# Attention scores on keys stored per head beside zeros, another element order in a head's closing product, and a pooled branch parked in DRAM

### What is the reference?

```python
# BATCH 8, SEQ 2048, D_MODEL 1024, 24 heads of 64 in 3 groups of 8,
# (window, dilation) = (128,1), (512,4), (2048,16); POOL_WINDOWS (2, 4, 8, 16)
h = rms_norm(x, norm_mix_pre)
u_pool, q, k, v, g_pool, g_attn = split(h @ w_in)      # 512 | 1536 | 1536 | 1536 | 1024 | 1024
y_pool = pool_mixer(u_pool, w_pool_grp, pool_scale) @ w_pool_br
q, k = apply_rope(q), apply_rope(k)                     # per head of 64
for each head group:                                    # 64 dilated steps each side + self
    s = (q . k over 64 channels) * 64 ** -0.5, masked to the window
    o = softmax(s) @ v,  lse = log of the softmax's denominator
o_attn = sum over the 3 groups of softmax(lse) * o      # per head slot: 8 slots of 64
y_attn = o_attn @ w_attn_br
mix = (sigmoid(g_pool) * y_pool + sigmoid(g_attn) * y_attn) @ w_out
x = x + rms_norm(mix, norm_mix_post)
f = (silu(h2 @ w_ffn_gate) * (h2 @ w_ffn_up)) @ w_ffn_down    # h2 = rms_norm(x, norm_ffn_pre)
x = x + rms_norm(f, norm_ffn_post)
```

### Which lines change?

- Keys: each slot has two key tiles now, one per head. Each holds its head's 64 rows and, on the other 64 partitions, zeros, which GpSimd writes once per slot (`kzero`). A score matmul takes all 128 rows of keys and queries. The eviction of a projected key becomes two, of 64 partitions each.
- `emit_norm`: its Ln writes the denominators in another element order, and its product walks the output `oattnT` with a step of 4 elements innermost where it was 16.
- The slots of q and k grow from 2048 to 3072 words. To make room `mixedT` shares space with slots 2 and 3: it is written to DRAM behind the pooled branch and read back near the end of the attention (three quarters at group 148, the last at 156). Several constants and rings move, and `Wu` now shares space with the weight buffers of q and k slots 2 and 3, which are loaded once `Wu` has been read.
- The second units of weights in the attention are due two groups earlier (6 to 4, 14 to 12).

```diff
--- before.py
+++ after.py
@@ -144,6 +144,7 @@
     c_icnt = din("c_icnt", (128, 1536))
     c_mask = din("c_mask", (128, 2560))
     y = nc.dram_tensor("y", [S, D], F32, kind="ExternalOutput").ap()
+    mx_dram = nc.dram_tensor("mx_dram", [128, 8192], BF16, kind="Internal").ap()
     dbg_out = {}
     if dbg:
         for name, shape in dbg.items():
@@ -229,13 +230,13 @@
         onesb = smbf[:, 640:704]
         psc = f32v(O_SM + 352, 4)
         stat = f32v(O_SM + 360, 128)
-        O_V = A + 8192
-        O_QK = A + 20480
+        O_V = A + 4096
+        O_QK = A + 16384
         O_WR = A + 28672
         O_WV = A + 32768
         O_CS = A + 34816
         oattnT = bfv(A, 4096).rearrange("p (j t) -> p j t", j=4)
-        mixedT = bfv(A + 4096, 4096).rearrange("p (g t) -> p g t", g=4)
+        mixedT = bfv(O_QK + 6144, 4096).rearrange("p (g t) -> p g t", g=4)
 
         stat_i = [0]
 
@@ -259,10 +260,10 @@
             return st[:, 2:3], r
 
         g0 = f32v(O_C1, 1024)
-        Wu = bfv(O_QK + 2048, 2048).rearrange("p (c f) -> p c f", c=8)
-        band = bfv(O_QK + 4096, 2304).rearrange("p (g v e t) -> p g v e t", g=4, v=3, e=3)
-        icnt = f32v(O_QK + 6400, 1536).rearrange("p (g v t) -> p g v t", g=4, v=3)
-        wgrp = bfv(O_QK + 7936, 256).rearrange("p (g d) -> p g d", g=4)
+        Wu = bfv(O_WR + 2048, 2048).rearrange("p (c f) -> p c f", c=8)
+        band = bfv(O_QK + 3072, 2304).rearrange("p (g v e t) -> p g v e t", g=4, v=3, e=3)
+        icnt = f32v(O_QK + 10240, 1536).rearrange("p (g v t) -> p g v t", g=4, v=3)
+        wgrp = bfv(O_QK + 5376, 256).rearrange("p (g d) -> p g d", g=4)
         DMA("pool", "c0", smbf, c_bf, writes=("smbf",))
         DMA("pool", "c0", band.rearrange("p g v e t -> p (g v e t)"), c_band, writes=("C1b",))
         tk.retoken("c0", ("smbf", "C1b"))
@@ -272,7 +273,7 @@
 
         def late_consts2():
             DMA("sp", "c1", psc, pscale, writes=("psc",))
-            DMA("sp", "c1", f32v(O_QK + 6400, 1536), c_icnt, writes=("C1i",))
+            DMA("sp", "c1", f32v(O_QK + 10240, 1536), c_icnt, writes=("C1i",))
             tk.retoken("c1", ("psc", "C1i"))
 
         DMA("pool", "w6", Wu, w_in[:, 0:512].rearrange("(c p) f -> p c f", p=128), writes=("Wu",))
@@ -366,19 +367,20 @@
         DUMP("hT", hT[:, 0, :], HT_ALL)
 
         def _rest():
-            grpT = bfv(O_V + 3072, 4096).rearrange("p (g t) -> p g t", g=4)
+            grpT = bfv(O_V + 6144, 4096).rearrange("p (g t) -> p g t", g=4)
             masks = bfv(O_C1, 1280)
             qs = [bfv(O_C1 + 1280 + i * 256, 256) for i in range(3)]
             den = [f32v(O_C1 + 2048 + i * 512, 512) for i in range(2)]
             PT = [bfv(O_C1 + 3072 + i * 256, 256) for i in range(6)]
             cosT = f32v(O_CS, 2048)
             sinT = f32v(O_CS + 2048, 2048)
-            QT = [bfv(O_QK + s_ * 2048, 1024) for s_ in range(4)]
-            KT = [bfv(O_QK + s_ * 2048 + 1024, 1024) for s_ in range(4)]
+            QT = [bfv(O_QK + s_ * 3072, 1024) for s_ in range(4)]
+            KT = [[bfv(O_QK + s_ * 3072 + 1024 + h_ * 1024, 1024) for h_ in range(2)] for s_ in range(4)]
             Vf = [bfv(O_V + s_ * 3072, 3072) for s_ in range(4)]
             Vn = [v_.rearrange("p (n j x) -> p n j x", n=NT, j=2) for v_ in Vf]
             issue_qk(0)
             issue_v(0)
+            tk.inherit(tuple(("wr", i) for i in range(4, 8)), ("Wu",))
             tk.inherit(("C1m", ("qs", 0), ("qs", 1), ("qs", 2)), ("C1g",))
             DMA("pool", "c4", f32v(O_CS, 4096), c_cs, writes=("cs",))
             DMA("pool", "c0", masks, c_mask, writes=("C1m",))
@@ -387,9 +389,19 @@
                 issue_qk(u)
 
             def vones(s_):
-                tk.op("pool", lambda e, o_=Vn[s_][:, :, :, 64:128]: e.memset(o_, 1.0), (), (("Vone", s_),))
-
+                tk.op("pool", lambda e, o_=Vn[s_][:, :, :, 64:128]: e.memset(o_, 1.0), (), (("Vone", s_), "pms"))
+
+            def kzero(s_):
+                for h_ in range(2):
+                    z = slice(64 - 64 * h_, 128 - 64 * h_)
+                    tk.op("pool", lambda e, o_=KT[s_][h_][z, :]: e.memset(o_, 0.0), (), (("Kz", s_), "pms"))
+
+            xr_old = tuple(("xr", i) for i in range(3))
+            p1_old = (tuple(("grp", g, i) for g in range(4) for i in range(NT)) + tuple(("hbf", i) for i in range(3)))
+            tk.inherit((("Vone", 1),), xr_old)
             vones(0)
+            kzero(0)
+            vones(1)
             pbanks = [[6, 7, 2, 3, 4, 5]]
             pb_i = [0]
             qs_i = [0]
@@ -408,10 +420,11 @@
 
             def flush_R(lag=0.0):
                 while pendR and pendR[0][5] + lag <= clock[0]:
-                    k, q_, dst, res, src, _ = pendR.pop(0)
+                    k, q_, outs, res, _, _ = pendR.pop(0)
                     MM(bank(k), rotR, qs[q_], start=False, stop=True, reads=(("qs", q_), "smbf"), writes=(("ps", k),),
                        mark=True, shared=True)
-                    ACT(dst, src, AF.Copy, reads=(("ps", k),), writes=(res,))
+                    for dst, src in outs:
+                        ACT(dst, src, AF.Copy, reads=(("ps", k), ("Kz", res[1])), writes=(res,))
 
             def pbank():
                 k = pbanks[0][pb_i[0] % len(pbanks[0])]
@@ -424,7 +437,7 @@
             def qk_step(u, m, tb, after=None):
                 jp, g = units[u]
                 slot = u % 4
-                buf = (QT, KT)[m][slot]
+                buf = QT[slot] if m == 0 else KT[slot]
                 k = pbank()
                 s_ = slot * 2 + m
                 for c in range(8):
@@ -437,16 +450,20 @@
                 tsl = slice(tb * 512, (tb + 1) * 512)
                 TT(qs[q_], bank(k), sinT[:, tsl], ALU.mult, reads=(("ps", k), "cs"), writes=(("qs", q_),))
                 TT(bank(k), bank(k), cosT[:, tsl], ALU.mult, reads=("cs",), writes=(("ps", k),))
-                if m == 1 and g == 0:
-                    dst, src = buf[:, tsl], bank(k)
-                elif m == 1 and g == 1:
-                    dst = buf.rearrange("p (c l) -> p c l", c=4)[:, :, tb * 128:(tb + 1) * 128]
-                    src = bank(k).rearrange("p (l c) -> p c l", c=4)
-                else:
-                    dst = buf.rearrange("p (c b a) -> p c b a", c=4, b=4)[:, :, :, tb * 32:(tb + 1) * 32]
-                    src = bank(k).rearrange("p (a b c) -> p c b a", b=4, c=4)
+                outs = []
+                for h_ in range(2) if m == 1 else (None,):
+                    pr = slice(0, 128) if h_ is None else slice(64 * h_, 64 * h_ + 64)
+                    b_ = buf if h_ is None else buf[h_]
+                    if m == 1 and g == 0:
+                        outs.append((b_[pr, tsl], bank(k)[pr, :]))
+                    elif m == 1 and g == 1:
+                        outs.append((b_[pr, :].rearrange("p (c l) -> p c l", c=4)[:, :, tb * 128:(tb + 1) * 128],
+                                     bank(k)[pr, :].rearrange("p (l c) -> p c l", c=4)))
+                    else:
+                        outs.append((b_[pr, :].rearrange("p (c b a) -> p c b a", c=4, b=4)[:, :, :, tb * 32:(tb + 1) * 32],
+                                     bank(k)[pr, :].rearrange("p (a b c) -> p c b a", b=4, c=4)))
                 made[("u", u)] = made.get(("u", u), 0) + 1
-                pendR.append((k, q_, dst, ("QK", slot, m, tb), src, clock[0]))
+                pendR.append((k, q_, outs, ("QK", slot, m, tb), None, clock[0]))
                 if m == 1 and tb == 3:
                     if u + 4 < 12:
                         issue_qk(u + 4)
@@ -567,15 +584,16 @@
             flush_R()
             MIX_ALL = tuple(("mixT", g, tb) for g in range(4) for tb in range(4))
             u_old = tuple(("u", i) for i in range(NT))
-            p1_old = (tuple(("grp", g, i) for g in range(4) for i in range(NT)) + tuple(("xr", i) for i in range(3)) +
-                      tuple(("hbf", i) for i in range(3)))
-            c_old = ("Wu", "C1b", "C1i", "wgrp")
+            DMA("sp", "mx", mx_dram, mixedT.rearrange("p g t -> p (g t)"), reads=MIX_ALL, writes=("mxd",))
             tk.inherit(tuple(("PT", i) for i in range(6)), ("C1g",))
-            tk.inherit(tuple(("Vone", s_) for s_ in (1, 2, 3)), p1_old)
-            tk.inherit(tuple(("QK", s_, m, tb) for s_ in (1, 2, 3) for m in range(2) for tb in range(4)), c_old)
+            tk.inherit(tuple(("Vone", s_) for s_ in (2, 3)), p1_old)
+            for s_, old in ((1, ("C1b", "wgrp")), (2, MIX_ALL), (3, MIX_ALL + ("C1i",))):
+                tk.inherit((("Kz", s_),) + tuple(("QK", s_, m, tb) for m in range(2) for tb in range(4)), old)
             tk.inherit(tuple(("oat", j, hh) for j in range(4) for hh in range(2)), u_old)
             for s_ in (1, 2, 3):
-                vones(s_)
+                kzero(s_)
+                if s_ > 1:
+                    vones(s_)
             pbanks[0] = [5, 6, 7]
             sbanks = [4]
 
@@ -599,7 +617,6 @@
             def emit_S(i):
                 jp, hh, g, tl = groups[i]
```

(45 more changed lines are left out.)

### Where does the old version spend its time?

The page is one execution under the profiler, slowest core; times in us unless marked ns, Lnnn a source line. Parts: engine busy times, 40 slices in busy tenths (PEclk is TensorE's granted clock), DMA queues, the critical chain, the costliest instruction groups (busy, mean ns, idle before and its releaser), DMA issues.

```text
span 1276.1 us, 18467 instructions; the slowest of 8 cores (1265.1 to 1276.1 us)
## 1 busy us (share of the span) xinstructions
PE 1147.3 (90%) x6504; PEld 562.0 (44%) x6504; DVE 538.9 (42%) x718; ACT 449.9 (35%) x833; POOL 97.5 (8%) x172
## 2 busy tenths in 40 slices
PE   0599999989899989979999885779999999999997
PEld 0266565434465433434444342334444444444443
DVE  1456445577564775463334585112211121122232
ACT  2453335445463554652222586111111111111211
POOL 2020200000000010001000011001111111000000
PEclk9999899989999999989999997989999999999999
DMA  9975232111301062118200586973533433023332
GB/s 203 219 119 55 26 34 25 16 19 18 34 10 17 10 83 26 17 50 99 17 1 1 169 234 167 163 78 34 50 34 34 45 38 33 3 97 119 112 99 99
DMA packets 113145, 86.43 MB, mean 68 GB/s; under 512 B 89632, under 2 KB 96928, under 8 KB 112800
## 3 DMA queue, kind: packets, MB, share of 16 engines
q0 software_dynamic: 100672, 40.43, 28.0%
q1 hardware_dynamic: 12384, 44.83, 10.9%
HBM read 106.79 MB, written 16.78 MB: 97 GB/s over the span
## 4 chain that ended last, share of the span: by engine, by line
PE 77%; DMA 9%; DVE 6%; ACT 4%; issue 4%; POOL 0%; DVEq 0%; ACTq 0%; SPq 0%; POOLq 0%
PE ps L172 65%; PE ps L169 11%; DVE arena L186 5%; ACT arena L183 3%; DMA arena<-w_fg 3%; DMA arena<-x 3%; DMA arena<-w_in 3%; DVE arena L189 1%; PE ps L175 1%; DVE ps L186 1%; ACT arena L256 0%; POOL arena L209 0%; DVE arena L200 0%; DVEq L68 0%; ACTq L68 0%
## 5 line engine op out<-in xcount | busy, mean ns | idle before, releaser
L172 PE MATMUL ps<-arena 128*128 128x512 bf16 (+2 forms) x4616 | 1001.5, 368 | 46.5 <-DMA arena<-w_fg 12.9
L172 PEld LDWEIGHTS ps<-arena 128*128 128x128 bf16 (+1 forms) x4616 | 427.6, 99 | 571.9 <-issue 143.7
L183 ACT ACTIVATE arena<-ps 128x512 bf16<-128x512 f32 (+4 forms) x540 | 338.9, 637 | 735.1 <-PE ps L172 598.0
L186 DVE TENSOR_TENSOR arena<-ps,arena 128x512 bf16<-128x512 f32 (+3 forms) x288 | 243.7, 865 | 375.4 <-PE ps L172 355.7
L169 PE MATMUL ps<-arena 128*128 128x256 bf16 (+3 forms) x1632 | 188.1, 254 | 26.7 <-DVE ps L186 24.6
L186 DVE TENSOR_TENSOR arena<-arena 128x512 bf16<-128x512 bf16 (+2 forms) x224 | 130.0, 582 | 159.4 <-ACT arena L183 137.6
L169 PEld LDWEIGHTS ps<-arena 128*128 128x128 bf16 x1632 | 120.9, 108 | 76.6 <-issue 60.5
L189 DVE SCALAR_TENSOR_TENSOR arena<-ps,arena 128x1024 f32<-128x1024 f32 x32 | 41.0, 1281 | 124.5 <-ACT arena L183 124.5
L183 ACT ACTIVATE arena<-arena 128x1 f32<-128x1 f32 (+3 forms) x144 | 73.3, 526 | 49.9 <-DMA arena<-x 31.7
L209 POOL DMA_DIRECT2D arena<-w_in x47 | 41.2, 885 | 425.0 <-PE ps L172 307.0
L186 DVE TENSOR_TENSOR ps<-ps,arena 128x512 f32<-128x512 f32 x96 | 67.2, 700 | 10.0
(11 more groups left out here) (19 smaller groups left out, 33.3 us busy)
## 6 DMA issues: line engine op xcount, KB each, us to landing
arena<-x SPq DMA_DIRECT2D x32, 512.0 KB, 6.1
y<-arena SPq DMA_DIRECT2D x32, 512.0 KB, 3.8
arena<-w_in POOLq DMA_DIRECT2D x40, 256.0 KB, 5.1
arena<-y SPq DMA_DIRECT2D x16, 512.0 KB, 4.6
arena<-w_fg POOLq DMA_DIRECT2D x22, 256.0 KB, 4.3
arena<-w_fu POOLq DMA_DIRECT2D x22, 256.0 KB, 5.4
arena<-w_fd POOLq DMA_DIRECT2D x1, 5632.0 KB, 41.3
arena<-w_in POOLq DMA_DIRECT2D x6, 512.0 KB, 7.0
```

The costliest lines, as they stand in the source:

```text
L172: tk.op("pe", lambda e: e.matmul(out, lhsT=lhsT, rhs=rhs, start=start, stop=stop), reads, writes, mark)
L183: tk.op("act", lambda e: e.activation(out=out, in_=in_, func=func, **kw), reads, writes)
L186: tk.op(eng, lambda e: e.tensor_tensor(out=out, in0=in0, in1=in1, op=op), reads, writes)
```

### How fast was the old version?

| what | before |
|---|---|
| time, median of 3 (lowest to highest) | 1276.79 us (1275.88 to 1277.36) |
| the profiled execution: its time, its span | 1277.6 us, 1276.1 us |
| spans of its 8 cores | 1265.1 to 1276.1 us |
| busy: PE, DVE, ACT, POOL (share of the span) | 1147.3 (90%), 538.9 (42%), 449.9 (35%), 97.5 us (8%) |

### What was predicted before the run?

TensorE was taken as the bound between about 60 and 560 us, with VectorE and ScalarE having room on average. Sum: 1276.8 - 30 - 15 + 9 = about 1241 us, range 1227 to 1257.

### Faster or slower?

Faster: a run takes 2.7% less time than it did.

The kernel after runs in 0.9727 of the time of the kernel before (95% interval 0.9707 to 0.9746): 1242.0 us, the median of executions between 1241.75 and 1243.6 us, against 1277.07 us. That is 35 us less. The forecast was 1241 us.

The account below looks back on a forecast made before the run.

Parts of the forecast that it names:

- The rows of the scores: Attention score matmuls: entering and leaving 64-row work costs TensorE roughly 0.18 us for each of 160 groups, some 30 us saved.
- the rival: Around score groups: 0.18 us belongs to semaphore waits, evictions reach the path, little VectorE time counts; about 1290 us, slower 0.04.
- The closing product: VectorE's product per head: 2335 ns to about 1 us, 40 us less VectorE, of which about 15 us should go.
- The second eviction: ScalarE's 48 key evictions each become two: 28 us more there, 8 us reaching TensorE at new units' scores and projection banks.
- Zeros, layout and the branch in DRAM: Memsets of zeros, the pooled branch's write and its reload: mostly hidden, 1 us added.

### Why the time was right and three of its terms were not

The main cause of the gain is that the score matmuls no longer leave the 128-row form (24.6 us with that alone), together with the shorter closing product (24 us), while doubling the key evictions gave about 15 us back. The ratios to the kernel before, of kernels in which one part at a time was changed, give a chain of three steps, each times 1276 us:

| step | ratio from, to | us |
|---|---|---|
| 128-row scores alone, nothing added | 1 to 0.9807 | -24.6 |
| the new closing product, zeros, new layout, earlier weights, branch in DRAM | 0.9807 to 0.9609 | -25.3 |
| each key evicted in two halves | 0.9609 to 0.9727 | +15.1 |
| sum | | -34.8 |

Each step is good to about 3 us. Taken out of the kernel after one at a time, the rows were worth 22 us, the product 24 and the second eviction 15.

- **The rows of the scores.** The prediction read 0.18 us per group from the distances between starts, 30 us for 160 groups, all on the path. The mechanism was right. TensorE's own cost is even 0.21 us (a round of scores and 20 value matmuls took 1.97 us, and 1.76 us with full rows), 34 us for 160 groups. But "all on the path" failed: with the full rows alone, the kernel before became 24.6 us faster, and its TensorE waited 7.5 us more for VectorE and ScalarE (49.5 against 42.0 us). With 64-row scores put back into the kernel after, the time rose by 22 us to 1263.5 us and rounds of 1.98 us came back, with every semaphore wait in its place. So the rival, that the gaps belong to semaphore waits, fell. The Trainium skill says that a change of tiling mode drains TensorE (TensorEngine Tiling (Array Packing), Key Properties). The trace agrees that going into 64-row work and out of it costs something, about 0.1 us each way here; it shows no drain as such.

- **The closing product.** The prediction had VectorE's product fall from 2335 ns to about 1 us and gave it 15 us. The product fell to 1298 ns, and with the old one put back into the kernel after the time rose by 24 us to 1264.7 us. The term was too small: it took a part of the 24.6 us of waits seen before, in a kernel whose TensorE was slower, and nothing for the clock. Between 60 and 600 us of the kernel after, with the old product, TensorE waited 38.4 us for VectorE (27.8 + 5.9 + 2.7 + 2.0), with the new one 17.9 us (10.9 + 4.4 + 0.6 + 2.0): 20.5 us, of which 3.5 go back as more waits for ScalarE. The other 7 us are not in the waits; a lower granted clock behind long waits can account for most of them (last section), which no run tested by itself. What part of 2335 to 1298 ns is due to the output's step (32 bytes before, 8 after) and what to the order of the reads from PSUM was not separated; but the reads from PSUM went from neighbouring elements to steps of 512 bytes, so that only the output came closer together. The Trainium skill says that SBUF wants at least two hits per 16-byte line (SBUF — State Buffer, Door 1: The DMA port swizzle); the output's steps of before and after lie on the two sides of that, and the trace agrees in direction.

- **The second eviction.** The prediction counted 28 us more on ScalarE, right (56.7 us for 96 halves, at 591 ns each), and let 8 us of it reach TensorE, at new units' scores and at the three projection banks. It was 15 us: with one eviction per key the kernel took 1226.2 us, TensorE's waits for ScalarE fell from 27.0 to 12.9 us and all of its waits from 45.9 to 34.3 us. Both places are there, and the size was half. Taken one by one, 16 waits of the kernel after, 16.3 us, end with a half eviction: 13 of projections for a bank (10.3 us) and 3 of a new unit's scores (6.0 us), where 11 had been expected. Another 16 waits, 8.4 us, are of score matmuls for an instruction of 128 partitions on the same engine, by the place in the order the exp that frees the one bank of the scores; the prediction had no term for these. ScalarE's mean load (97 of 150 us) hides that its work bunches up: in one case the two halves of a key stand behind a head's Ln and Exp, and a projection waits 1.57 us for its bank.

- **Zeros, layout and the branch in DRAM.** The prediction gave them 1 us. In the chain above, the second step holds them together with the closing product, 25.3 us, and that product alone is worth 24 us; what remains is zero within the intervals (the 24 us were measured with two evictions per key, the 25.3 with one). TensorE waited for none of their transfers: the four reads of the branch were issued between 498.5 and 509.7 us and landed within 9.5 us, before their first use behind 522.9 us. No wait of TensorE for a transfer stands in its list from 60 to 600 us, so the deferred load of weights cost nothing seen either.

The mechanisms were right, but that the sum came within 1 us is luck. It gave 30 us to the rows (24.6 measured) and 8 us of loss to the evictions (15.1), together 12 us too hopeful, and 15 - 1 us to the second step (25.3), 11 us too cautious.

### What carries over to other kernels?

Where short groups of 64-row matmuls stand between 128-row ones, compare the distance between starts and not the busy time: 0.1 us on the way in and 0.1 us on the way out is a price per group, and zeros beside the operand can be cheaper than it. But price what makes the zeros possible: splitting an eviction by partitions doubles its cost on ScalarE, and here that took back 15 of 50 us. An engine at half load still holds up the first engine where its instructions bunch; look at what stands in its queue ahead of the instruction that is waited for.

### What had not been expected of the hardware

The clock granted to TensorE depended on the closing product. With the old one, before or in the kernel after, the stretch from 220 to 320 us ran at a granted clock of 0.95 to 0.98 on all eight cores; with the new one it ran at 1.00 on all eight, with 128-row and with 64-row scores alike. These are the stretches of 100 and 180 us from 220 us on, one core each, first of the kernel before, then of the kernel after (span, busy times of PE, PEld, DVE, ACT and POOL, clock, DMA share, GB/s):

```profile
220.00:320.00 100.00, 90.92 (x601) 41.11 (x599) 69.77 (x102) 51.97 (x91) 6.12 (x7) 0.96 0.18 17
320.00:500.00 180.00, 165.68 (x1194) 88.69 (x1195) 112.85 (x167) 91.22 (x155) 10.24 (x12) 0.95 0.26 30
```

```profile
220.00:320.00 100.00, 88.13 (x721) 54.15 (x732) 65.44 (x112) 68.34 (x117) 6.99 (x8) 1.00 0.22 20
320.00:500.00 180.00, 159.78 (x1213) 101.13 (x1230) 103.81 (x175) 113.20 (x193) 10.36 (x13) 0.97 0.28 30
```

A closer look at the kernel before shows the drop behind a long wait. The timeline of TensorE, and the stretches around it:

```profile
474.72 0.58 PE L169 MATMUL ps<-arena 128*128 128x512 bf16 x1 [3.83 <-DVE ps L186]
475.10 4.27 PE L172 MATMUL ps<-arena 128*128 128x512 bf16 x10
479.16 0.63 PE L169 MATMUL ps<-arena 128*128 128x512 bf16 x1
...
481.40 1.56 PE L172 MATMUL ps<-arena 128*128 128x512 bf16 x7
```

```profile
470.00:475.00 5.00, 1.17 (x6) 0.34 (x5) 4.77 (x7) 1.81 (x3) 0.00 (x0) 0.89 1.20 163
475.00:480.00 5.00, 5.00 (x13) 1.26 (x11) 4.87 (x6) 1.30 (x3) 0.87 (x1) 0.50 0.10 9
480.00:485.00 5.00, 5.00 (x55) 2.35 (x55) 2.87 (x6) 2.28 (x4) 0.00 (x0) 0.93 0.58 56
```

TensorE is busy for 1.17 of 5 us, and the next 5 us run at 0.50, the 1.2 GHz level: the row of ten from 475.10 holds eight matmuls of 512 columns, which start 0.43 us apart (475.10, 475.53, 475.95, 476.38), and two of scores; in the row of seven from 481.40 those of 512 columns start 0.21 to 0.22 us apart again. So such a wait cost twice, once as idle time and once as slow matmuls behind it. From 100 to 620 us the kernel after ran at a mean granted clock of 0.98 on all eight cores, and at 0.96 on six and 0.97 on two of them with the old closing product put back. A loss of 0.01 to 0.02 over 520 us is an estimate of 5 to 10 us, and somewhat less since a part of the slow time is idle; that is about the 7 us that its waits leave open. That the clock is the cause of those 7 us was read from the traces and not tested by itself.
